# Two mixings and two output additions of the attention heads change places in VectorE's order

### Which function is being tuned?

```python
def diff_attention(q, k, v, lam):          # q, k: 8 heads x 2 maps x 64; v: 8 heads x 128
    for each block of 128 queries:
        s = einsum('bhcqd,bhckd->bhcqk', q_block * 64 ** -0.5, k)
        s = where(k_pos <= q_pos, s, -inf)
        p = softmax(s)                                  # of both maps, c = 0 and 1
        a = p[:, :, 0] - lam * p[:, :, 1]               # the "mixing"
        o = einsum('bhqk,bhkv->bhqv', a, v)
```

### What does the change do?

Two instructions' places on VectorE change, and nothing else: no instruction is added or removed, and no wait is edited. The list of every other engine stays as it was.

- Step 3, in heads with an output product (1 to 7): `da_mix(h, 4)` is written ahead of the addition (1,1) and no longer behind it.
- Step 6, in the same heads: the addition (6,1) is written ahead of `da_mix(h, 7)` (behind the maxima and `da_q_low`) and no longer behind it.

```diff
@@ -3213,8 +3213,10 @@
                             da_max(h, 7)
                             if not last:
                                 da_q_low(h + 1, 1)
+                            for d in tiles[:1]:
+                                da_out_add(h - 1, d, 1)
                             da_mix(h, 7)
-                        for d in tiles[:1]:
+                        for d in () if i == 6 else tiles[:1]:
                             da_out_add(h - 1, d, 1)
                         for d in tiles[1:]:
                             for n in range(2):
@@ -3230,13 +3232,15 @@
                     if i == 3:
                         for d in tiles:
                             for n in range(1 if d == tiles[0] else 0, 2):
+                                if (d, n) == (tiles[1], 1):
+                                    da_mix(h, 4)
                                 da_out_add(h - 1, d, n)
                     if out and i == 1:
                         da_norm(h - 1)
                     if out and i == 2:
                         for e in range(2):
                             da_result(h - 1, e)
-                    if i + 1 < KT and i != 6:
+                    if i + 1 < KT and i != 6 and not (out and i == 3):
                         da_mix(h, i + 1)
```

### What did one profiled run look like?

How to read it: one execution, slowest core, us unless ns; L and a number is a source line. 1 busy time by engine, 2 the same in 40 slices (tenths; PEclk the granted TensorE clock), 3 DMA queues, 4 the chain that set the end, 5 groups by cost and what they waited for, 6 DMA issues and landing times.

```text
span 2822.0 us, 39172 instructions
## 1 busy us (share of the span) xinstructions
PE 2695.2 (96%) x14026; PEld 2156.7 (76%) x14026; DVE 1507.1 (53%) x2293; ACT 1032.9 (37%) x1792; POOL 1378.5 (49%) x895
## 2 busy tenths in 40 slices
PE   7999999999988999999997999999989999999997
PEld 2588888888767777777775888888768878887885
DVE  6665545544565556656556644636475022225667
ACT  3642222232244433333332222331342165555342
POOL 0577677677643422132321334334344466776665
PEclk9999999999999999999998999999999999999999
DMA  9211111111121010011110111112132232223333
GB/s 387 100 53 52 45 58 51 47 53 52 51 71 51 23 37 30 30 31 36 37 30 15 53 53 45 52 45 60 62 118 98 89 104 89 74 82 122 125 115 139
DMA packets 67519, 202.25 MB, mean 72 GB/s; under 512 B 17620, under 2 KB 23892, under 8 KB 65256
## 3 DMA queue, kind: packets, MB, share of 16 engines
q1 hardware_dynamic: 46624, 169.46, 18.2%
q10 hardware_dynamic: 20808, 31.61, 3.3%
HBM read 171.61 MB, written 29.44 MB: 71 GB/s over the span
## 4 chain that ended last, share of the span: by engine, by line
PE 87%; DVE 6%; ACT 3%; issue 2%; DMA 1%; POOL 1%; ACTq 0%; DVEq 0%; SPq 0%; POOLq 0%
PE ps L1047 27%; PE ps L1049 26%; PE ps L1048 26%; PE ps L1460 2%; PE ps L1115 1%; PE ps L1471 1%; DVE acc L2947 1%; PE ps L1842 1%; PE ps L1223 1%; PE ps L1190 1%; DMA mod_big<-mod_w 1%; PE ps L1201 0%; DVE da_al L3164 0%; DVE tree L2787 0%; PE ps L1148 0%
## 5 line engine op out<-in xcount | busy, mean ns | idle before, releaser
L736 POOL TENSOR_TENSOR slab_hi<-slab_raw,zero 128x1024 fp32r<-128x1024 f32 x103 | 199.4, 1936 | 982.9 <-PE ps L1049 894.0
L1047 PE MATMUL ps<-h_hi,slab_hi 128*128 128x512 f32 x1616 | 644.8, 399 | 15.8 <-POOL h_lo L754 7.0
L1048 PE MATMUL ps<-h_lo,slab_hi 128*128 128x512 f32 x1616 | 633.5, 392 | 0.0
L1049 PE MATMUL ps<-h_hi,slab_lo 128*128 128x512 f32 x1616 | 633.0, 392 | 0.0
L1047 PEld LDWEIGHTS ps<-h_hi,slab_hi 128*128 128x128 f32 x1616 | 305.2, 189 | 92.6 <-issue 16.7
L1049 PEld LDWEIGHTS ps<-h_hi,slab_lo 128*128 128x128 f32 x1616 | 305.0, 189 | 66.8
L1048 PEld LDWEIGHTS ps<-h_lo,slab_hi 128*128 128x128 f32 x1616 | 305.3, 189 | 60.1
L740 POOL TENSOR_TENSOR slab_lo<-slab_raw,slab_hi 128x1024 fp32r<-128x1024 f32 x103 | 252.5, 2451 | 9.7 <-DVE mean L3047 1.7
L2973 DVE SCALAR_TENSOR_TENSOR resid<-ps,mod,resid 128x512 f32<-128x512 f32 x320 | 224.5, 751 | 0.5 <-issue 0.3
L801 POOL TENSOR_TENSOR slab_lo<-slab_raw,slab_hi 128x512 fp32r<-128x512 f32 x124 | 161.8, 1312 | 43.5 <-ACT slab_hi L2073 42.9
L1049 PE MATMUL ps<-t_hi,slab_lo 128*128 128x512 f32 x368 | 143.9, 391 | 0.0
(11 more groups left out here) (464 smaller groups left out, 5901.0 us busy)
## 6 DMA issues: line engine op xcount, KB each, us to landing
slab_raw<-w_in SPq DMA_DIRECT2D x168, 512.0 KB, 3.6
mod_big<-mod_w SPq DMA_DIRECT2D x12, 2048.0 KB, 12.3
slab_raw<-w_c SPq DMA_DIRECT2D x43, 512.0 KB, 3.6
res_scr<-resid ACTq DMA_DIRECT2D x4, 2048.0 KB, 7.2
resid<-res_scr ACTq DMA_DIRECT2D x2, 4096.0 KB, 12.3
gv_scr<-sg_t ACTq DMA_DIRECT2D x4, 2048.0 KB, 7.3
slab_raw<-gv_scr SPq DMA_DIRECT2D x16, 512.0 KB, 3.4
uz_scr<-gu_out SPq DMA_DIRECT2D x16, 512.0 KB, 3.0
```

What stands on the lines that cost most here:

```text
L736: pool.tensor_tensor(hi, raw[slot][:], zeros, ALU.add).then_inc(hi_done.sem, 1)
L1047: pe.matmul(dst, w_h, r_h, start=first, stop=False, skip_group_check=True)
L1048: pe.matmul(dst, w_h, r_l, start=False, stop=False, skip_group_check=True)
L1049: return pe.matmul(dst, w_l, r_h, start=False, stop=last, skip_group_check=True)
```

### How long did it take before?

| | us |
|---|---|
| median of the runs | 2831.89 |
| the undisturbed runs | 2830.58, 2831.89 |
| the profiled execution, its own time | 2823.75 |
| the span of that profile | 2822.0 |

### Did it help?

Change in run time: +0.52%.

| kernel | median us | runs | to the kernel before, with 95% interval |
|---|---|---|---|
| before | 2831.60 | 2830.36 to 2834.77, and one of 7166.03 | |
| changed | 2846.58 | 2844.69 to 2848.37 | 1.0052 (1.0041 to 1.0062) |

One of the six executions of the kernel before took 7166.03 us, far from all others; it is in no ratio, and without it the median is 2831.31 and the cost 15.3 us. The profiled executions lie further apart, 2823.75 and 2844.69 us, so +20.9.

A forecast was written before the change was run, and what follows sets the result against it. TensorE, busy for 96% of the span, was taken to bound the kernel. The terms +14.3 - 2.4 - 1.6 + 6.8 = +17.1 us on a median of 2831.9 gave 2849.0 us, with a range of 2838 to 2860.

The forecast's parts named there:

- the largest term: Heads 1 to 6, turn of block 7: starts 2.38 us later in each, +14.3 us in six heads.
- The sum: Whole kernel: +14.3 - 2.4 - 1.6 + 6.8 = +17.1 us, put on the median 2831.9: 2849.0 us.
- What bounds the kernel: Whole kernel: TensorE, busy 96% of the span; VectorE's order matters only through what TensorE waits for.
- Part 1: Mixing of block 4 ahead of addition (1,1): (3,0) starts 0.34 us earlier a head, -2.4 us in seven heads.
- Part 2 in heads 1 to 6: Addition (6,1) ahead of the mixing of block 7: turn (7, part 0) starts 2.38 us later, +14.3 us in six heads.
- The clock: Behind TensorE's new wait in heads 1 to 6: four falls of six, 1.7 us each, +6.8 us.
- Rival B: Heads 1 to 6: every new wait costs a fall of the clock, +20.5 us, 2852.4 us; chance 0.17.
- rival C: Heads 1 to 6: no fall of the clock, +10.3 us, 2842.2 us; chance 0.17 with one or two falls.
- Part 2 in head 7: Addition (6,1) fits into VectorE's idle time ahead of the mixing: turn (7, part 0) starts earlier, -1.6 us.
- Rival A: Heads 1 to 6: later TensorE waits take the delay in, not slower, -1.6 us, 2830.3 us; chance 0.08.
- Rival D: Heads 1 to 6: clock stays low twice as long, +30.7 us, 2862.6 us; chance 0.06.
- Rival E: Both moves: addition and mixing move inside idle time only, no effect, 2831.9 us; chance 0.05.

The follow-up runs named there:

- part 2 alone: Kernel before with only addition (6,1) moved ahead of the mixing of block 7, heads 1 to 7; block 4 as before: 2858.19 us, ratio 1.0093.
- part 2 in head 7 alone: Changed kernel, but heads 1 to 6 keep addition (6,1) behind the mixing of block 7; block 4's move stays in all seven heads: 2829.27 us, ratio 0.9994.
- the two with the new waits filled: Changed kernel and part 2 alone, each with 16 unread TensorE products ahead of block 7's turn in heads 1 to 6: 2842.43 and 2845.74 us.
- the two rests ahead: Changed kernel with `da_k_low` and `da_turn_low` of (6, part 1) ahead of the mixing of block 7 in heads 1 to 6: 2851.13 us, one run.
- part 1 alone: Kernel before with only the mixing of block 4 moved ahead of addition (1,1), block 7 as before: 2825.51 us, ratio 0.9986.

### Why was the prediction right, term by term?

The mechanism was right, and so were the size and the sign of the largest term. That the median came within 2.4 us of the forecast is partly luck. The sum was made for the profiled pair, and these are 20.9 us apart, 3.8 more than forecast, most of it in head 7. The medians are 15.0 apart, 2.1 less, since the profiled execution of the kernel before lay so far under its median; the prediction had carried its whole distance to the median, 8.1 us, over to the changed kernel, where it is 1.9.

**What bounds the kernel.** Right. The delay of TensorE's one turn came through in full, and VectorE's busy time did not matter.

**Part 1, -0.34 us a head.** Measured 0.36 at the first product of (3,0), and 0.5 over a head, since a half that starts without a wait is itself 0.1 us shorter. The sum left that out, and its bound of 0.44 is just passed. It is a gain in the timed runs by itself.

**Part 2 in heads 1 to 6, +2.38 us a head.** Measured 2.37. The step that carried it was to look at the addition's own idle time before the change: VectorE waited for the product of (6,1), so the addition was late by its product and not by its place, and there was nothing to win. Together with part 1 a head should grow by 2.04 us; it grew by 1.9, and part 1's further 0.1 is the difference.

**The clock, four falls of 1.7 us.** The profile had five of six, at 1.4 to 1.6 us each. How many the timed runs had is not known: what the 15.0 us leave over the structural terms, 4.7 us by those of the forecast, would be three, but the work behind head 7 alone scatters by more than this. Rival B (all six) and rival C (none) were both too sure. The price, 1.7 us of clock, came as 1.4 to 1.6 us of time. The rule of the Trainium skill that I set beside it ("TensorE: Matmul & The Clock Gate", "HAM oscillation — how this bites in real kernels"), a fall at every wait, is nearly met in the profile, with five heads of six; but behind the same wait of 2.46 us one head kept its clock. One count in the prediction is off: of its eight waits of 1.8 to 3.2 us the timeline has seven, four with a fall. The window from 41 to 47 lies over one of 1.54 us.

**Part 2 in head 7, -1.6 us.** Wrong, in sign. The mechanism was there: TensorE's long wait broke in two, the turn of block 7 came 6.70 us after the maxima and no longer 8.19 (1.49 earlier, 1.6 forecast), and from the maxima to the first product of the last values it took 11.8 us and no longer 12.9. Here are those products and the gating, of the kernel before and of the changed one (its maxima stand at 1542.18, those of before at 1522.74):

```profile
1535.63 0.39 PE L1047 MATMUL ps<-da_ah,da_vh 128*128 128x256 f32 x1 [1.41 <-DVE da_al L3164]
```

```profile
1538.72 0.76 DVE L3171 TENSOR_TENSOR da_o<-ps,da_z 128x256 f32<-128x256 f32 x2 [3.15 <-PE ps L1049]
```

```profile
1553.97 0.58 PE L1047 MATMUL ps<-da_ah,da_vh 128*128 128x256 f32 x1 [1.41 <-DVE da_al L3164]
```

```profile
1558.87 0.76 DVE L3171 TENSOR_TENSOR da_o<-ps,da_z 128x256 f32<-128x256 f32 x2 [4.96 <-PE ps L1049]
```

The same first product takes 0.39 us before and 0.58 after, and VectorE waits 3.15 us for the values before and 4.96 after. To the gating it is 16.0 us before and 16.7 after: the 1.1 us were given back and 0.7 more. The windows say why: 18 us from about the same place, and below it the low stretch alone, before and after:

```profile
1525.00:1543.00 18.00, 11.88 (x62) 9.12 (x63) 10.45 (x15) 5.33 (x11) 8.87 (x4) 0.81 0.00 1
1526.75:1533.75 7.00, 4.04 (x12) 2.86 (x13) 4.83 (x8) 0.60 (x1) 0.34 (x1) 0.51 0.00 0
```

```profile
1544.00:1562.00 18.00, 12.45 (x58) 9.77 (x58) 9.58 (x15) 5.30 (x10) 8.51 (x4) 0.72 0.05 10
1547.75:1558.25 10.50, 7.73 (x31) 6.57 (x32) 3.62 (x6) 1.19 (x2) 6.70 (x4) 0.51 0.00 0
```

Before, the first 2.7 us of the low stretch fell into TensorE's idle time (until 1529.48), and the clock was back at its upper level by the time of the values. With the wait broken in two, the low stretch lasted until 1558.25, and the values from 1553.97 fell into it. I had written that a fall could be added or taken here, 1.7 either way, and took the middle; the failing step is that I took the two as equally likely. All six kernels with part 2 in head 7 as it stands and no filling there (changed, part 2 alone, part 2 in head 7 alone, the two with the new waits filled, the two rests ahead) had the longer low stretch, and take 16.7 to 17.2 us from the maxima to the gating; the kernel before and part 1 alone take 16.0. The kernel with the addition ahead of the mixing's last instruction kept the short stretch, and there the move does win: 15.3 us.

**The sum.** For the pair of profiles it is 20.9 us. Six heads grow by 1.87 us of structure, 11.2; the falls in them add 7.5; head 7 grows by 1.0; and 0.4 had come before the first changed instruction was reached (the last gating of head 0 stands at 956.1, not 955.7). That is 20.1, and the other 0.8 us lies behind head 7, in work that the change does not touch. For the medians it is 15.0; how many falls each timed run had is not to be seen in it, since only its mean clock is known (0.982 to 0.984).

**Rival A** is out: each later wait of a head has its old length. **Rival D** came up in other kernels: part 2 alone lost twice as much clock in two heads of six, the kernel with the two rests ahead in one; in the changed kernel none of heads 1 to 6 did. **Rival E** is out: the turn had no spare time, and came 2.37 us later.

### What carries over to other kernels?

Before moving an instruction forward in an in-order list, read what ended the idle time ahead of it: if that is its own input, the move wins nothing, and everything that now stands behind it waits for that input too. Cost the move as what is queued behind, by the engine that waits last. And in a kernel bound by TensorE, a wait that moves or splits also moves the low stretches of its clock; one that fell in part into idle time before may fall into work after.

### What did the runs show of the hardware?

- Waits of 2.46 us, alike to some hundredths and in the same surroundings, are followed by a fall in five heads and by none in one, in the changed kernel as with part 2 alone; waits of 1.3 us had one in two heads of six. In the kernel before, a wait of 1.84 us (until 2089.6) and one of 1.51 us (until 28.2) had one too.
- A fall's cost depends on what follows. In the loop of the changed kernel it was 1.4 to 1.6 us of time for 1.7 us of clock. With part 2 alone two heads lost 3.4 us of clock, behind the same waits, and took 2.6 to 2.7 us more than the head without a fall.
- The clock also moves the times of work that no edit touches: what lies behind head 7 took 1283.3 us in one profile, with 12 us of clock lost, and 1291.3 in another, with 22.5. Part 2 alone and the changed kernel differ by 11.6 us in the timed runs, stably (2854.9 to 2859.8 against 2844.7 to 2848.4 us), where part 1 is worth some 3; only 2.5 us of the rest are placed, in the two long falls. Where the others arise in the timed runs is open.
- Products that nothing reads, put into TensorE's waits and kept shorter than these, held the clock at its upper level there and, in heads 1 to 6, delayed nothing (the turn 3.43 us behind (7,0), 3.44 without them). In the profiles this gave 7.3 us in the changed kernel's heads 1 to 6, 10.0 in those of part 2 alone and 5.0 in head 7; in the timed runs some 3 to 4, 12.5 and some 3 us.
